# Experts: w1 in fp32 from the ring on doubled rows, w3 with stacked row halves, all rests of pieces on VectorE

**Trace summary.** One profiled execution on the slowest core, in us unless ns is written; L12 is line 12 of the kernel. 1 busy time (PEld: TensorE's weight loads), 2 busy tenths in 40 slices (PEclk: granted clock), 3 DMA queues, 4 the chain that ended last, 5 costly groups with the idle time before them and its releaser, 6 DMA issues.

```text
span 1888.8 us, 22933 instructions
## 1 busy us (share of the span) xinstructions
PE 1722.7 (91%) x7380; PEld 1247.7 (66%) x7380; DVE 1135.3 (60%) x1474; ACT 893.3 (47%) x1195; POOL 841.0 (45%) x443
## 2 busy tenths in 40 slices
PE   2899999989999898989878998895999999999996
PEld 2688888777876786548667557684566666566664
DVE  5776773643143265245465233316899899999986
ACT  3554452522313212123332123422788888888885
POOL 0588885243433334104202013021566776776674
PEclk9899999999999898999858999896999999999998
DMA  8344353321221432511203243024899999999994
GB/s 290 100 120 115 102 194 100 108 103 58 90 95 45 156 112 78 201 67 63 89 1 89 88 143 124 1 90 166 309 377 370 376 378 375 376 382 382 381 377 150
DMA packets 135406, 340.94 MB, mean 181 GB/s; under 512 B 14581, under 2 KB 66045, under 8 KB 110506
## 3 DMA queue, kind: packets, MB, share of 16 engines
q1 hardware_dynamic: 127938, 320.71, 46.9%
q0 software_dynamic: 5200, 8.41, 2.0%
q10 hardware_dynamic: 2200, 10.92, 1.5%
HBM read 329.78 MB, written 18.87 MB: 185 GB/s over the span
## 4 chain that ended last, share of the span: by engine, by line
PE 64%; DVE 12%; POOL 9%; issue 8%; ACT 5%; DMA 1%; DVEq 1%; POOLq 0%; ACTq 0%; SPq 0%
PE ps L699 14%; PE ps L700 14%; PE ps L701 14%; PE ps L671 10%; POOL parts L2280 6%; PE ps L1024 3%; PE ps L1025 3%; POOL out L2303 2%; PE ps L681 2%; ACT arena L1401 2%; DVE arena L1530 2%; DVE arena L2172 1%; PE ps L986 1%; PE ps L904 1%; PE ps L877 1%
## 5 line engine op out<-in xcount | busy, mean ns | idle before, releaser
L2248 POOL TENSOR_TENSOR parts<-ring,parts 128x1024 fp32r<-128x1024 f32 x150 | 371.9, 2485 | 797.0 <-ACT parts L1074 793.8
L1371 ACT CAST parts<-ring 128x1024 fp32r<-128x1024 f32 x384 | 396.4, 1048 | 93.5 <-PE ps L701 70.3
L699 PE MATMUL ps<-parts,act_parts 128*128 128x512 f32 (+2 forms) x1088 | 428.3, 394 | 6.6 <-DVE act_parts L2161 1.5
L701 PE MATMUL ps<-parts,act_parts 128*128 128x512 f32 (+2 forms) x1088 | 424.5, 390 | 0.0
L700 PE MATMUL ps<-parts,act_parts 128*128 128x512 f32 (+2 forms) x1088 | 423.8, 389 | 0.0
L2132 DVE TENSOR_TENSOR parts<-ring,parts 128x1024 fp32r<-128x1024 f32 x289 | 394.0, 1413 | 25.9 <-ACT parts L1371 18.9
L1074 ACT CAST parts<-ring 128x1024 fp32r<-128x1024 f32 x150 | 155.5, 1047 | 387.5 <-PE ps L701 297.9
L2280 POOL TENSOR_TENSOR parts<-ring,parts 128x1024 fp32r<-128x1024 f32 x95 | 262.5, 2764 | 144.6 <-ACT parts L1371 143.9
L699 PE MATMUL ps<-act_parts,parts 128*128 128x512 f32 x640 | 253.7, 396 | 10.9 <-DVEq L1657 6.1
L700 PE MATMUL ps<-act_parts,parts 128*128 128x512 f32 x640 | 251.4, 393 | 0.0
L701 PE MATMUL ps<-act_parts,parts 128*128 128x512 f32 x640 | 251.2, 392 | 0.0
(11 more groups left out here) (251 smaller groups left out, 1870.6 us busy)
## 6 DMA issues: line engine op xcount, KB each, us to landing
ring<-in_w SPq DMA_DIRECT2D x192, 1024.0 KB, 7.3
ring<-in_w_in SPq DMA_DIRECT2D x30, 1024.0 KB, 7.2
ring<-in_w_in SPq DMA_DIRECT2D x34, 512.0 KB, 5.3
ring<-in_w_ada SPq DMA_DIRECT2D x12, 1024.0 KB, 14.3
ring<-in_w_ret_out SPq DMA_DIRECT2D x8, 1024.0 KB, 6.2
ring<-in_w_out SPq DMA_DIRECT2D x8, 1024.0 KB, 10.3
ring<-in_w_in SPq DMA_DIRECT2D x16, 256.0 KB, 4.2
gates_dram<-arena ACTq DMA_DIRECT2D x8, 512.0 KB, 5.6
```

Of the source, the lines that this page charges most:

```text
L699: pe.matmul(o, lhs[1], rhs[0], start=start, stop=False)
L701: return pe.matmul(o, lhs[0], rhs[0], start=False, stop=stop)
L1371: act.copy(parts[:, n % 4, 0, :], ring[:, j, n % 4 * 1024:(n % 4 + 1) * 1024]).then_inc(piece_hi, 1)
L2248: pool.tensor_tensor(parts[:, g % 4, 1, :], ring[:, st.place(j), k * 1024:(k + 1) * 1024], parts[:, g % 4, 0, :].bitcast(F32), ALU.subtrac ...
```

**Old kernel.**

| what | value |
|---|---|
| time, median of 3 runs (lowest, highest) | 1890.9 us (1889.59, 1892.11) |
| profiled execution: its time, its span | 1890.6 us, 1888.8 us |
| PE (TensorE matmul) busy over the span | 1722.7 us, 91% |
| DVE (VectorE), ACT (ScalarE), POOL (GpSimd) busy | 1135.3, 893.3, 841.0 us |
| HBM read | 329.78 MB |

**Reference program.**

```python
D_MODEL, D_EXPERT, N_EXPERTS, TOP_K = 1024, 512, 32, 2
...
    def run_block(args):
        xblk, e = args
        hid = jax.nn.silu(xblk @ w1[e]) * (xblk @ w3[e])
        return hid @ w2[e]
...
    y = jnp.zeros((T + 1, D), jnp.float32).at[slot_tok].add(yb.astype(jnp.float32) * slot_w[:, None])[:T]
```

**Patch.** w1 is no longer split: TensorE multiplies it in fp32 straight out of the ring, by an unsplit copy of the rows that ScalarE writes twice side by side, so that the result stands in both halves of the 128 partitions. w3 is used as w2 was: high and low rows side by side, two products for each 128 rows of weight. The gate works on all 128 partitions, and the two halves of the hidden values are added by the turn, now a product with two identity matrices one above the other. Pieces of w3 and w2 go round seven pairs of parts; all rests are VectorE's. A half of w1's ring buffer is free for the next load once TensorE has read it. The diff, cut to its core:

```diff
-        xgT = act_parts[:, 0:2 * KT * SLOTS].rearrange("p (h t n) -> p h t n", h=2, t=KT)
+        xgT = act_parts[:, 0:2 * KT * SLOTS].rearrange("p (t h n) -> p t h n", h=2, t=KT)
         hidT = act_parts[:, 2 * KT * SLOTS:2 * (KT + 4) * SLOTS].rearrange("p (t h n) -> p t h n", h=2, t=4)
         parts = sb("parts", [P, 4, 2, 1024], F32R)
+        more_parts = act_parts[:, 2048:8192].rearrange("p (s h n) -> p s h n", s=3, h=2)
+
+        def piece_parts(n):
+
+            s = (n - 4) % 7
+            return parts[:, s] if s < 4 else more_parts[:, s - 4]
...
-            def expert_weights(j, expert, before=None):
+            def expert_half(j, n, expert):
 
                 src = experts_w[j][bass.ds(expert, 1)].rearrange("o p n -> p (o n)")
+                sp.dma_start(ring[:, j, n * 2048:(n + 1) * 2048],
+                             src[:, n * 2048:(n + 1) * 2048]).then_inc(half_landed[2 * j + n], 16)
+
+            def split_half(j, n, expert, blocks):
+
+                for c in range(2):
+                    sp.wait_ge(piece_split[4 * j + 2 * n + c], blocks)
+                sp.nop().then_inc(settled, 1)
+                expert_half(j, n, expert)
+
+            def w1_first(expert, blocks):
+
+                sp.wait_ge(w1_half_used, blocks)
+                sp.nop().then_inc(settled, 1)
+                expert_half(0, 0, expert)
+
+            def w1_second(expert, stage, i=0):
+
+                st = banks[stage]
+                sp.wait_ge(bank_filled[st.place(1)], st.before(1, i) + 1)
+                sp.nop().then_inc(settled, 1)
+                expert_half(0, 1, expert)
+
+            for j in (1, 0, 2):
+                sp.wait_ge(weights_used[j], chunks["moe"].before(j))
                 for n in range(2):
-                    dst, half = ring[:, j, n * 2048:(n + 1) * 2048], src[:, n * 2048:(n + 1) * 2048]
-                    for c in range(2):
-                        if before is not None:
-                            sp.wait_ge(piece_split[4 * j + 2 * n + c], before)
-                    sp.dma_start(dst, half).then_inc(half_landed[2 * j + n], 16)
-
-            for j in (2, 0, 1):
-                sp.wait_ge(weights_used[j], chunks["moe"].before(j))
-                expert_weights(j, 0)
+                    expert_half(j, n, 0)
             sp.wait_ge(row_ready, 3 * MT)
             sp.dma_start(h3_rows.rearrange("(m p) d -> p m d", p=P), h3_tok).then_inc(h3_stored, 16)
             sp.dma_start(out_v, x).then_inc(out_done, 16)
-            for j in range(2):
-                expert_weights(j, 1, 1)
+            w1_first(1, 1)
+            for n in range(2):
+                split_half(1, n, 1, 1)
+            w1_second(1, "moe_first")
...
+                w1_first(e, r + 2)
+                for n in range(2):
+                    split_half(1, n, e, r + 2)
+                w1_second(e, "moe", r)
+                for n in range(2):
+                    split_half(2, n, e_before, r + 1)
...
-                    o = bank(stage, 1 + j, i)[0:SLOTS, :]
-                    for n in range(4):
-                        pe.wait_ge(piece_split[4 * j + n], b + 1)
-                        for c in range(2):
-                            t = 2 * n + c
-                            mm = split_product(o, hi_lo(xgT[:, :, t, :]), hi_lo(parts[:, n, :, c * 512:(c + 1) * 512]),
-                                               t == 0, t == KT - 1)
-                        if n == 3:
-                            filled(stage, 1 + j, mm)
-                        else:
-                            mm.then_inc(moe_used[n], 1)
+                o = bank(stage, 1, i)
+                for t in range(KT):
+                    if t % 4 == 0:
+                        pe.wait_ge(half_landed[t // 4], (b + 1) * 16)
+                    mm = pe.matmul(o, xg_whole[:, t].rearrange("p h s -> p (h s)"), ring[:, 0, t * 512:(t + 1) * 512],
+                                   start=t == 0, stop=t == KT - 1)
+                    if t == 3:
+                        mm.then_inc(w1_half_used, 1)
+                filled(stage, 1, mm)
+                o = bank(stage, 2, i)
+                for n in range(4, 8):
+                    pe.wait_ge(piece_split[n], b + 1)
+                    w = piece_parts(n)
+                    for c in range(2):
+                        t = 2 * (n - 4) + c
+                        rows = xgT[:, t].rearrange("p h s -> p (h s)")
+                        pe.matmul(o, rows, w[:, 0, c * 512:(c + 1) * 512], start=t == 0, stop=False)
+                        mm = pe.matmul(o, rows, w[:, 1, c * 512:(c + 1) * 512], start=False, stop=t == KT - 1)
+                    if n == 7:
+                        filled(stage, 2, mm)
+                    else:
+                        mm.then_inc(up_used, 1)
...
+                    w = piece_parts(8 + n)
                     for g in range(2):
                         rows = hidT[:, n].rearrange("p h s -> p (h s)")
-                        pe.matmul(ys[g], rows, parts[:, n, 0, g * 512:(g + 1) * 512], start=n == 0, stop=False)
-                        mm = pe.matmul(ys[g], rows, parts[:, n, 1, g * 512:(g + 1) * 512], start=False, stop=n == 3)
+                        pe.matmul(ys[g], rows, w[:, 0, g * 512:(g + 1) * 512], start=n == 0, stop=False)
+                        mm = pe.matmul(ys[g], rows, w[:, 1, g * 512:(g + 1) * 512], start=False, stop=n == 3)
                         if n == 3:
                             filled("moe", 4 + g, mm)
                     if n < 3:
-                        mm.then_inc(moe_used[n], 1)
+                        mm.then_inc(down_used, 1)
 
             def turn_hidden(stage, b, i=0):
                 pe.wait_ge(hid_ready, b + 1)
-                turn_slots(stage, 3, hid, 4, i)
+                o = bank(stage, 3, i)
+                pe.nop().then_inc(settled, 1)
+                for q in range(4):
+                    mm = pe.matmul(o[:, q * SLOTS:(q + 1) * SLOTS], hid.rearrange("s (p t) -> s t p", t=4)[:, q, :],
+                                   twice, start=True, stop=True)
+                filled(stage, 3, mm)
...
-                act.copy(xgT[:, 0].rearrange("p t n -> p (t n)"), full(stage, k, i)).then_inc(xgT_hi, 1)
-
-            def up(stage, b, first, i=0, ends=None):
-                for n in range(first, first + 3):
-                    high(n, b, used=pieces[stage].before(n, i))
-                high(first + 3, b, ends=ends)
-                if first == 4:
-                    act.activation(sg_h[0:SLOTS, :], full(stage, 1, i)[0:SLOTS, :], ACT.Sigmoid).then_inc(sg_h_ready, 1)
+                o = full(stage, k, i).rearrange("p (t n) -> p t n", t=KT)
+                act.copy(xg_whole, o.unsqueeze(2).to_broadcast([P, KT, 2, SLOTS])).then_inc(xgT_hi, 1)
+                act.copy(xgT[:, :, 0, :], o).then_inc(xgT_hi, 1)
+
+            def gate(stage, i=0):
+                act.activation(sg_h, full(stage, 1, i), ACT.Sigmoid).then_inc(sg_h_ready, 1)
...
-                up("moe", r + 2, 0, r + 1, ends=("moe", 5, r))
+                high(4, r + 2, ends=("moe", 5, r))
+                for n in (5, 6):
+                    high(n, r + 2, used=r * 3 + n)
+                high(7, r + 2, ends=("moe", 2, r))
                 low_rows(r)
                 high_hidden("moe", r)
-                up("moe", r + 2, 4, r + 1, ends=("moe", 1, r + 1))
-                down(r + 1)
+                for n in (8, 9, 10):
+                    high(n, r + 1, used=r * 3 + (n - 7))
+                gate("moe", r + 1)
+                high(11, r + 1, used=r * 3 + 7)
...
-                w = slot_w[0:SLOTS, b:b + 1] if isinstance(b, int) else slot_w[0:SLOTS, bass.ds(b, 1)]
-                moe(dve.scalar_tensor_tensor(out=hid[0:SLOTS, :], in0=full(stage, 2, i)[0:SLOTS, :], scalar=w,
-                                             in1=t_h[0:SLOTS, :], op0=ALU.mult, op1=ALU.mult))
+                w = slot_w[:, b:b + 1] if isinstance(b, int) else slot_w[:, bass.ds(b, 1)]
+                moe(dve.scalar_tensor_tensor(out=hid, in0=full(stage, 2, i), scalar=w, in1=t_h, op0=ALU.mult, op1=ALU.mult))
...
-                    low(n, r * 12 + (20 + n))
+                for n in (4, 5, 6, 7):
+                    low(n, r * 8 + (8 + n))
                 low_hidden("moe", r + 1, r)
+                low(8, r * 8 + 16)
                 add_rows(r)
-                for n in (4, 5, 6):
-                    low(n, r * 12 + (20 + n))
+                for n in (9, 10):
+                    low(n, r * 8 + (8 + n))
                 gate("moe", r + 2, r + 1)
-                for n in (8, 9, 10):
-                    low(n, r * 12 + (20 + n))
+                low(11, r * 8 + 19)
...
+                add_to_out(r)
                 turned("moe", r + 1)
                 gather(r + 3)
-                low(3, r * 12 + 23)
-                add_to_out(r)
-                for n in (7, 11):
-                    low(n, r * 12 + (20 + n))
```

(104 more changed lines are left out.)

**After the run.** Slower: a run takes 18.5% more time than it did.

The changed kernel takes 2237.12 us (median of 4 runs, 2236.03 to 2238.78), the kernel before 1890.24 us in the same comparison: a ratio of 1.1846, 95% interval 1.1824 to 1.1868. That is 347 us slower.

A forecast was written before the change was run, and what follows sets the result against it. TensorE alone binding, its terms gave -1.2 us a block, times 32 blocks -38 us, so 1853 us; the DMA, expected to become the new wait, takes back about half: 1872 us, range 1851 to 1892.

The forecast's parts named there:

- waits for its rests that go: TensorE's waits for GpSimd's rests, 1.06 us a block, would go because all rests are now VectorE's.
- The DMA engines as nearly full, taking back half of the gain: Experts' stage: loads alone ask 16.5 us a block at 382 GB/s; DMA becomes the new wait, taking back about half.
- The exchange on TensorE: Per block on TensorE: w1 in fp32 goes from 5.5 to 7.0 us, w3 with fewer matmuls from 5.5 to 3.7.
- the hidden turn: Turn of the hidden values on TensorE: becomes four real fp32 products, some 0.2 us more a block (estimate).
- VectorE and ScalarE don't take over: Neither becomes the bound: VectorE loses one of nine rests of 1.4 us a block, ScalarE four of twelve casts.
- The strongest way to slower: DMA already full, w1's halves held in the ring leave it gaps: 0.3 us more a block, 1900 us; slower 0.18.

**Why the prediction was wrong.**

The forecast was 1872 us, faster, for a change that made the kernel 347 us slower.

**Main cause: the new place of the row gather in GpSimd's loop, which the prediction did not look at.** The prediction booked GpSimd's part of the change as a pure gain, 1.06 us a block of waits for its rests that go, and took the gather of the token rows only as bytes on top of the DMA's. Besides taking the three rests from GpSimd, the change put the add of block r to the output ahead of the gather of a later block's rows. The add waits until that block's w2 products are done and its halves summed, and in TensorE's order the turn of the gathered rows stands ahead of the next block's w2 products. So each block's gather waits for the last block's result, and each result for the last gather. The links of that circle run one after another: 29.2 us a block on average (28.4 in the shortest turns) where it had been 17.37. With that one line alone put back behind the gather, and the same products, splits and ring, the kernel took 1880.1 us instead of 2237.1 us: 357 us less. The diff showed the moved line. I read it as the removal of work from GpSimd and asked only what each engine has to do, and not what each wait now stands behind.

With the gather first a block takes 17.45 us on average, so the circle costs 11.8 us a block. TensorE's wait for the rows is 304.9 us in 31 blocks, 9.8 us each. Another 1.9 us is the clock. After each wait the first products of w2 start 0.43 us apart, and later ones 0.23 us; the 16 products take 5.7 us on average, and 3.8 us in a steady block with the gather first. In one such turn the mean granted clock was 0.62 in the wait and 0.70 over the products behind it, so TensorE spent part of both at its lower level (1.2 GHz), after standing idle; in steady blocks with the gather first it stayed at 1.00, the higher level (2.4 GHz). The Trainium skill ("TensorE: Matmul & The Clock Gate", section "Wait — 56ns, not 53.3ns?") has 426.7 and 215.7 ns between starts of 512 columns at the two levels; the trace agrees on the slow one with 0.43 us; for the fast one it has 0.23 us, which is what counts here.

**The gather's landing: not in the sum, and long.** It took 7.7 us (median), against 2.9 us for the first gather of the stage. It was no shorter with the gather ahead of the scatter (7.85 us), and 3.4 us with the weights' loads in the loop cut to a quarter, so that the products run on stale data. At this point of the block the DMA share is full (1.03 in the wait): SyncE issues six loads of 1 MB between 1693.2 and 1701.7 us, and the last of them are still on their way when the gather goes out at 1702.3 us. The Trainium skill ("DMA: Bandwidth & Descriptors", section "Queues, rings and completion order") says that an engine takes turns between the queues that have work for it, a packet at a time; that a small gather is slowed by loads in another queue agrees with these landings. The cut of the loads brought 135 of the 357 us; the other 222 us, over 60%, stay with the circle as it is when the gather lands in 3.4 us.

**The DMA engines as nearly full, taking back half of the gain: right that they take time back, wrong in how much and in why.** A busy share of 1.00 leaves the rate open: with the gather first one stretch of 5 us moved 421 GB/s at a share of 1.00, and the changed kernel 372 GB/s at 1.03 in 7 us. I had taken 382, the highest average of a slice of 47 us, for the limit. With a quarter of the bytes and the gather first, a steady block took the same 17.14 us. So the loads' bytes don't set the pace of each block. They took time back in another way. In the execution traced, three gathers in 29 blocks came too late for TensorE, each at the end of a chain of a weight load that landed after 12.0 to 12.5 us, its cast, the sum, the scatter's landing and the gather's; with the loads cut none did. That cost 8.7 us, where the forecast had 19, but it is more than the 31 x 0.23 = 7 us that TensorE's steady blocks gained. The Trainium skill ("DMA: Bandwidth & Descriptors", section "Where 436 GB/s comes from") puts the ports' ceiling at 435 GB/s; the 421 GB/s lie below it, though single slices of 0.85 us read up to 463. The same section has loads from HBM bound at about 358 GB/s a core; here a core moved 378 GB/s over 100 us, and the measurement decides.

**The exchange on TensorE: right for w1, w3 and the lost waits, wrong for the hidden turn.** With the gather first, w1 takes 6.92 us (7.0 forecast), w3 3.65 (3.7), and the waits for GpSimd's rests are gone. The turn of the hidden values, now four real fp32 products with two records each, takes 1.69 us where the four transpositions took about 0.6 us: 1.1 us more, and not 0.2. This term cancels most of the rest. A steady block falls from 17.37 to 17.14 us, 0.23 us and not 1.2. The kernel with the gather first is 7 us faster and not 38. That 31 x 0.23 is also 7 us is luck: the three late gathers take more than that again, the stage as a whole is no shorter in the trace (587.7 us against 587.2), and where the 7 us come from stays open.

**VectorE and ScalarE don't take over: right.** With the gather first they are busy 75 and 65 of 100 us, before the change 91 and 84.

**The strongest way to slower named the wrong wait.** It was loads starved by w1's halves held in the ring, at 1900 us. With these halves held in the same way and the gather first, the kernel is 7 us faster than before, and the loads at full size cost it only the 8.7 us above.

**What to carry to other kernels.**

When a diff reorders two calls in the loop of an engine that is nearly idle, write down for each call what it waits for and who waits for it, over the turn of the loop: a prefetch placed behind a wait for the current result stops being a prefetch. Busy sums can't show this, since the engine at fault was busy 16 of 100 us. With one buffer for the fetched rows the fetch should be issued as soon as the buffer is free, ahead of anything that waits for a result.

When a stage is at a DMA share of 1.00, test whether the bytes bind before taking the average rate for a limit: finer slices, or a run with fewer bytes, show how much room is left. The same run shows a second price of full engines, that single transfers land late. And take the mean over all turns of a loop, not one steady turn: 17.14 and 17.45 us differ by more than the change was worth.

**What the runs showed of the hardware.**

A transposition by TensorE and a product with two stacked identity matrices differ much in fp32: for the same 512 elements a row, 4 transpositions of 64 rows took 0.6 us, 4 products over 128 rows 1.69 us, recorded as 8 with weight loads of 0.32 us each, against 4 of 0.20 us.

An indirect gather of 64 rows of 4 KB landed in 2.9 us on quiet engines (DMA share 0.10), in 3.4 us (median) where the stage moved 71 to 75 GB/s, and in 7.7 us beside loads at the engines' full share.

VectorE's rest of a 128x1024 piece took 1.22 us (mean) when GpSimd had none to take, against 1.42 us before, so its rests fell from 9 x 1.42 = 12.8 to 8 x 1.22 = 9.8 us a block.
